# Two transformer blocks on one core: attention keys stored side by side instead of padded with zeros

## The diff under test

Keys are kept as five plain tiles, as the queries are, and not in 14 padded ones. A score matmul reads only its head's 64 partitions, or 32 for the halves of kind C, of the queries and of the keys. VectorE writes a key tile with one instruction in place of two or four, and the padded region is no longer cleared.

```diff
-        PK = R[:, 4096:11264].rearrange("p (t n) -> p t n", t=14)
+        KN = R[:, 4096:6656].rearrange("p (t n) -> p t n", t=5)
...
             for tile in (6, 7, 0, 1, 2, 3, 4, 5):
                 for qt in range(2):
-                    q = QT[:, tile, 256 * st + 128 * qt:256 * st + 128 * qt + 128]
+                    q0 = 256 * st + 128 * qt
                     subs = []
                     for half in range(2):
+                        h = 2 * (tile % 2) + half
                         if tile < 4:
-                            ks, vo = [half], 64 * half
+                            kt, d, vo = 0, 64, 64 * half
                         elif tile < 6:
-                            h = 2 * (tile - 4) + half
-                            ks, vo = [2 + h], 128 + 64 * h
+                            kt, d, vo = tile - 3, 64, 128 + 64 * h
                         else:
-                            h = 2 * (tile - 6) + half
-                            ks, vo = [6 + 2 * h, 7 + 2 * h], 384 + 64 * h
-                        sub = dict(qk=[(q, PK[:, x, k0:k0 + nk]) for x in ks], v=[V[:, j, vo:vo + 64] for j in range(k0 // 128, 4)])
+                            kt, d, vo = tile - 3, 32, 384 + 64 * h
+                        rows = [slice(r, r + d) for r in range(64 * half, 64 * half + 64, d)]
+                        sub = dict(qk=[(QT[r, tile, q0:q0 + 128], KN[r, kt, k0:k0 + nk]) for r in rows],
+                                   v=[V[:, j, vo:vo + 64] for j in range(k0 // 128, 4)])
...
-        def padded(name, st):
-
-            kind, d = kind_of(name)
-            f = FIRST[kind] + (128 // d) * int(name[2:] or 0)
-            return [(slice(d * x, d * x + d), PK[d * x:d * x + d, f + x, 256 * st:256 * st + 256]) for x in range(128 // d)]
+        def keys(name, st):
+            return KN[:, KTILES.index(name), 256 * st:256 * st + 256]
...
-                            q.wait_ge(*zeroed("pk"))
-                            for ro, to in padded(name, st):
-                                last = stt(to, src[ro], g[ro], bank.ap[ro, 0:256], ALU.mult, ALU.mult)
-                            last.then_inc(*normed.mark(tag, name))
+                            stt(keys(name, st), src, g, bank.ap[:, 0:256], ALU.mult, ALU.mult).then_inc(*normed.mark(tag, name))
...
-                            q.wait_ge(*zeroed("pk"))
-                            for ro, to in padded(name, st):
-                                last = e.tensor_tensor(to, src[ro], b.ap[ro], ALU.add)
-                            last.then_inc(*roped.mark(tag, name))
+                            e.tensor_tensor(keys(name, st), src, b.ap, ALU.add).then_inc(*roped.mark(tag, name))
...
-            e.memset(R[:, 4096:11264], 0.0).then_inc(*zeroed.mark("pk"))
```

More of the change, by code:

```diff
@@ L208, in build @@
         QTILES = [t for t in TILES if t[0] == "q"]
-        FIRST = {"a": 0, "b": 2, "c": 6}
         GAIN = {name: GS[:, i:i + 1] for i, name in enumerate(["ka", "qa", "qb", "kb", "qc", "kc"])}
@@ L327, in names_of @@
             return TILES if l < DEPTH - 1 or st == 0 else KTILES
-        def kind_of(name):
-            return name[1], 32 if name[1] == "c" else 64
         def qk_raw(name, st):
             return QT[:, QTILES.index(name), 256 * st:256 * st + 256] if name[0] == "q" else KRAW[st][:, KTILES.index(name), :]
-        def padded(name, st):
-            kind, d = kind_of(name)
-            f = FIRST[kind] + (128 // d) * int(name[2:] or 0)
-            return [(slice(d * x, d * x + d), PK[d * x:d * x + d, f + x, 256 * st:256 * st + 256]) for x in range(128 // d)]
+        def keys(name, st):
+            return KN[:, KTILES.index(name), 256 * st:256 * st + 256]
         def sync(q):
```

## The program it belongs to

```python
def softmax_attend(q, kvs, s_spec, o_spec, scale):
    s = jnp.concatenate([jnp.einsum(s_spec, q, k) for k, _ in kvs], axis=-1) * scale
    p = jax.nn.softmax(s, axis=-1)
    ...
def diff_attend(q, kvs, lam, scale):
    s = jnp.concatenate([jnp.einsum('bhmqd,bhmkd->bhmqk', q, k) for k, _ in kvs], axis=-1) * scale
    p = jax.nn.softmax(s, axis=-1)
    w = p[:, :, 0] - lam * p[:, :, 1]
    ...
def mixer_a(q, k, v, q_ctx, k_ctx, v_ctx, ...):
    q = apply_rope(rms_norm(heads(q, A_HEADS), gq), cos, sin)
    k = apply_rope(rms_norm(heads(k, A_KV_HEADS), gk), cos, sin)
    k_ctx = rms_norm(heads(k_ctx, A_KV_HEADS), gk)
    ...                                   # tokens attend to 256 + 256 keys, the context to its own 256
```

## Where the time went without the edit

| what | value |
|---|---|
| time, median of 3 runs | 2387.16 us (2380.6 to 2392.33) |
| the profiled execution | 2387.49 us, span 2385.7 us |
| TensorE busy | 2235.6 us, 94% |
| VectorE busy | 1597.8 us, 67% |
| ScalarE busy | 1315.2 us, 55% |
| GpSimd busy | 608.1 us, 25% |

### Its profile

The page is one execution under the profiler, slowest core; times in us unless marked ns, Lnnn a source line. Parts: engine busy times, 40 slices in busy tenths (PEclk is TensorE's granted clock), DMA queues, the critical chain, the costliest instruction groups (busy, mean ns, idle before and its releaser), DMA issues.

```text
span 2385.7 us, 42372 instructions
## 1 busy us (share of the span) xinstructions
PE 2235.6 (94%) x17272; PEld 2075.4 (87%) x17272; DVE 1597.8 (67%) x2433; ACT 1315.2 (55%) x2172; POOL 608.1 (25%) x572
## 2 busy tenths in 40 slices
PE   6999988999999999999998999998998999998998
PEld 5886767999999988669998888998997898998997
DVE  7556555677777766666777668965555667965554
ACT  6436876555555563775555655564444656565443
POOL 5007652033233202611331113311110103411110
PEclk9999999999999999999999999998999999998999
DMA  8434433455455544324553444453553433553552
GB/s 326 154 112 168 159 133 135 154 188 187 162 184 187 184 143 141 134 89 142 195 189 132 144 139 159 160 178 127 191 186 131 146 130 128 175 171 125 190 190 89
DMA packets 103201, 378.90 MB, mean 159 GB/s; under 512 B 11584, under 2 KB 11744, under 8 KB 101984
## 3 DMA queue, kind: packets, MB, share of 16 engines
q1 hardware_dynamic: 101520, 367.31, 45.2%
q10 hardware_dynamic: 1488, 8.89, 1.0%
HBM read 375.10 MB, written 1.05 MB: 158 GB/s over the span
## 4 chain that ended last, share of the span: by engine, by line
PE 34%; issue 8%; DVE 5%; ACT 4%; POOL 3%; DVEq 0%; POOLq 0%; ACTq 0%
PE ps L365 10%; PE ps L366 10%; PE ps L367 10%; PE ps L422 2%; POOL R L2469 1%; DVE WL L1550 1%; ACT WH L925 1%; POOL R L2428 1%; DVE RST L1586 1%; DVE TMP L1560 1%; PE ps L379 1%; PE ps L380 1%; PE ps L385 0%; POOL X L2249 0%; PE ps L804 0%
## 5 line engine op out<-in xcount | busy, mean ns | idle before, releaser
L365 PE MATMUL ps<-X,WH 128*128 128x256 f32 x4384 | 1245.0, 284 | 13.6 <-DVE WL L1550 11.7
L366 PE MATMUL ps<-X,WH 128*128 128x256 f32 x4384 | 1229.2, 280 | 0.0
L367 PE MATMUL ps<-X,WL 128*128 128x256 f32 x4384 | 1228.8, 280 | 0.0
L1550 DVE TENSOR_TENSOR WL<-RAW,WH 128x1024 fp32r<-128x1024 f32 (+2 forms) x616 | 824.5, 1358 | 470.4 <-ACT WH L925 469.7
L925 ACT ACTIVATE WH<-RAW 128x1024 fp32r<-128x1024 f32 (+3 forms) x704 | 721.6, 1046 | 405.5 <-PE ps L367 377.0
L365 PEld LDWEIGHTS ps<-X,WH 128*128 128x128 f32 x4384 | 828.8, 189 | 33.2 <-DVE WL L1550 16.5
L366 PEld LDWEIGHTS ps<-X,WH 128*128 128x128 f32 x4384 | 828.9, 189 | 1.6
L367 PEld LDWEIGHTS ps<-X,WL 128*128 128x128 f32 x4384 | 828.5, 189 | 0.0
L2224 POOL TENSOR_TENSOR WL<-RAW,WH 128x1024 fp32r<-128x1024 f32 x88 | 212.2, 2433 | 112.8 <-ACT WH L925 112.8
L2367 POOL TENSOR_TENSOR TMP<-TMP 128x256 f32<-128x256 f32 x66 | 48.8, 740 | 501.6 <-ACT TMP L1261 498.1
L1560 DVE SCALAR_TENSOR_TENSOR TMP<-ps,PARS,TMP 128x255 f32<-128x255 f32 x264 | 124.2, 480 | 9.3 <-ACT TMP L1257 0.6
(11 more groups left out here) (189 smaller groups left out, 2420.7 us busy)
## 6 DMA issues: line engine op xcount, KB each, us to landing
RAW<-w_dram SPq DMA_DIRECT2D x674, 512.0 KB, 3.4
RAW<-w_dram SPq DMA_DIRECT2D x16, 480.0 KB, 3.1
BIG<-big_dram ACTq DMA_DIRECT2D x4, 1024.0 KB, 5.0
RAW<-w_dram SPq DMA_DIRECT2D x8, 320.0 KB, 2.7
RAW<-w_dram SPq DMA_DIRECT2D x6, 384.0 KB, 3.3
XT<-x_dram ACTq DMA_DIRECT2D x2, 1024.0 KB, 8.8
CONS<-con_dram ACTq DMA_DIRECT2D x1, 1774.0 KB, 8.3
out_dram<-XT SPq DMA_DIRECT2D x1, 1024.0 KB, 3.9
```

The source lines that it names most:

```text
L365: e.matmul(out, a.hi, b.hi, start=start and i == 0, stop=False, skip_group_check=open_bank)
L366: e.matmul(out, a.hi, b.lo, start=False, stop=False, skip_group_check=open_bank)
L367: last = e.matmul(out, a.lo, b.hi, start=False, stop=stop and i == n - 1, skip_group_check=open_bank)
L1550: e.tensor_tensor(weights(i).lo, raw(i), weights(i).hi.bitcast(F32), ALU.subtract).then_inc(*w_lo.mark(i))
```

## On the chip

New time over old: 0.9977, so close to no change.

| what | before | after |
|---|---|---|
| time, median of 20 runs each | 2386.24 us (2380.6 to 2392.33) | 2382.07 us (2375.08 to 2388.03) |
| ratio, 95% interval | | 0.9977 (0.9968 to 0.9987) |
| span of the profiled execution | 2385.7 us | 2376.4 us |
| TensorE busy | 2235.6 us | 2219.1 us |
| VectorE busy | 1597.8 us | 1573.5 us |

By the ratio the kernel is 0.23% faster, some 5.5 us (the medians differ by 4.2 us), where 16 us were forecast. The time lies inside the range, but the gain is a third of the forecast.

A forecast was written before the change was run, and what follows sets the result against it. TensorE was taken to set the pace in attention: 25.6 us saved on scores, less 5 us and a third for waits, leaves 14 us; key writes add 3 us. Forecast 2370 us, range 2348 to 2388 us.

The forecast's parts named there:

- main term: In both blocks' attention, score matmuls of heads on different partitions overlap on TensorE, leaving 14 us of gain.
- The term for the writes: VectorE loses 36 key copies of 0.48 us, but TensorE waited only 2.0 us for one: 3 us over both blocks.
- The overlap: In attention scores, one head's second pass runs under the next's first: two-head units four slots to three, differential eight to five.
- The price of one more change of the array's shape: Each attention unit pays some 0.10 us on TensorE for it: 48 units, 5 us.
- the discount: In attention, of the 21 us left about a third falls into waits on softmax, leaving 14 us.
- the saving of the scores: Ceiling for attention's scores: plain units save 0.43 us, differential ones 1.28 us, 25.6 us with the 256-key stream.

## Looking back

### Why the forecast had the direction right and the size wrong

**The gain was the writes.** The change made the kernel 0.23% faster, about 5.5 us. With only the unpadded storage and VectorE's single key writes kept, and the scores over all 128 partitions (which then sum both heads of a tile, at TensorE's old cost), it gained 0.33% (0.19% to 0.48%), about 7.9 us. With only the narrow scores kept, it gained 0.02% (a loss of 0.08% to a gain of 0.13%). So the writes are the cause of the measured gain, and the scores add nothing that the runs can see. The forecast had them the other way round, 14 us from the scores and 3 us from the writes: that it had the direction right was luck as far as its main term goes.

**The term for the writes was too small.** The forecast counted 3 us over both layers, from one wait of 2.0 us ahead of layer 0's scores. By the two profiled executions layer 0 gave only 1.1 us: the changed kernel ran 0.8 us late before layer 0's attention and 0.3 us early before layer 1's. Layer 1 gave another 8.3 us by the end of its attention. There TensorE had little but two modulation steps to do beside the key writes: 22 instructions of 12.4 us became 7 of 5 us, TensorE waits of 3.4 and 1.7 us vanished, the passes behind the first of them ran at the higher clock, and the first scores started 7.1 us earlier. A VectorE instruction over 32 partitions took the same 0.48 us as one over 128, so splitting a tile by heads had multiplied its cost.

**The overlap was right, and larger than forecast.** The forecast let the second pass of one head run under the first of the next, four slots becoming three. Two heads overlapped wholly: scores to values took 1.06 us in place of 1.82. Four matmuls on 32 partitions each took 1.14 us in place of 3.60, 3.2 times faster. The Trainium skill, in "TensorE: Matmul & The Clock Gate" under "Measured speedup vs the span model", gives 3.07 times for four row tiles of 32 partitions and 512 columns; this trace agrees, in float32. In layer 0 the busy time of the score passes shrank from 60.3 to 37.1 us with the narrow scores alone. The price of one more change of the array's shape was about right too: from transposes to scores took 1.02 us in place of 0.93, where 0.10 us more were forecast.

**The step that failed is the discount.** The forecast took 25.6 us as the saving of the scores, 5 us off for changes of the array's shape and a third of the rest for waits, and so let 14 us reach the end. Nothing reached it. With the narrow scores alone, counted from the start of each pass to that of the next, the scores of layer 0's attention took 22.4 us less, but the other passes, in the same number, took 15.6 us more and TensorE idled 9.4 us more: 195.2 us in all, in place of 192.6. The forecast took TensorE for the engine that sets the pace; with the shorter scores VectorE's softmax work sets it in places. The scores had also been the work that covered VectorE's copy of the transposed weights. Shorter, they end ahead of it: TensorE idled 1.97 us in one such place, and its passes behind it started 0.21 us apart where they had started 0.12 us apart. The granted clock over this stretch was 0.90 in place of 0.98; at the lower level, 1.2 GHz, the same 16 value passes took 2.10 us that took 1.09 us at 2.4 GHz. Over whole executions the mean clock was 0.964 to 0.973 in the 32 of the changed kernel and of the one with narrow scores alone, and 0.971 to 0.981 in the 36 with scores over 128 partitions. Undisturbed units, each one turn of the attention loop, did gain, 5.68 us in place of 6.36, and the disturbed ones gave it back, one taking 9.44 us.

**What stays open.** Idle matmuls put into the waits of the first units held the clock at 0.98 at 204 to 290 us, where it had been 0.90, and cut the 9.44 us unit to 7.62 us. But behind them the clock was 0.89, layer 0's attention took as long as without them (196.8 against 197.1 us), and the kernel's total, 0.35% under the kernel before (0.23% to 0.48%), is not told apart from that of the change. How many of the lost microseconds belong to the clock and how many to the waits is not shown by a run. One trace does not settle a few microseconds either: with the writes alone the clock also fell, to 0.92 at 330 to 400 us, with scores as wide as before. Issuing every narrow score twice cost 18 us over the change (2400.17 against 2382.07 us) for some 38 us of added passes, so score time is neither free in attention nor paid in full; and it brought the clock back to 0.98 in one stretch but left it at 0.90 and 0.91 in two others, so the cause of each fall is not settled in every place.

### What to carry to other kernels

Before counting time saved on the busiest engine, ask what its work was covering: look in the timeline for the wait that comes next once it is shorter, and at the granted clock, which fell here where the engine began to idle. A VectorE operation split by partitions cost a full instruction for each piece here (0.48 us), so count pieces and not elements, and look for them in the stage where nothing else runs. Test the two halves of a change apart; here the half that looked like a side effect was all of the gain.

### What the runs showed of the hardware

Float32 matmuls on separate quarters of the partitions ran side by side without any change to the instructions but their operands: eight passes of 512 columns took 1.14 us, where eight over all 128 partitions took 3.60 us.

One key write of 128 by 256 took 2.52 us where its like took 0.43, as a GpSimd instruction that splits weights began just ahead of it (after the change, timeline of VectorE and GpSimd):

```profile
947.70 0.43 DVE L1682 TENSOR_TENSOR R<-PTB,TMP 128x256 f32<-128x256 f32 x1
...
948.74 2.39 POOL L2212 TENSOR_TENSOR WL<-RAW,WH 128x1024 fp32r<-128x1024 f32 x1
948.88 2.52 DVE L1682 TENSOR_TENSOR R<-PTB,TMP 128x256 f32<-128x256 f32 x1 [0.36 <-POOL PTB L2265]
```

The write ended 0.27 us after the split did. The Trainium skill, in "SBUF — State Buffer" under "Summary: rules for kernel authors", says that a VectorE instruction with two inputs in SBUF, the on-chip memory, and a GpSimd one that reads SBUF block each other, the second until the first is done; the trace agrees: the inputs of the write and of the split lie in SBUF, and the write, begun second, ended just behind the split.
